# Nine of 24 modulation sums per layer kept in SBUF and summed over partitions at two later places of a two-layer diffusion trunk

## The chip, the cores and the metric

The kernel runs on one core of a Trainium2 chip. The metric is the device time of one execution in microseconds. The trace comes from one profiled execution. Engines are named as in the profile: PE is TensorE's matmuls, PEld its weight loads, DVE VectorE, ACT ScalarE, POOL GpSimd, SP SyncE. All data are f32; an f32 matmul shows in the trace as two passes, each a weight load and a matmul.

## The reference

Two layers of a trunk over 640 tokens (512 latent ones, conditioned by c, and 128 context ones, conditioned by c_ctx), with 1024 features. Cut to what the change touches:

```python
def adaln(cond, w, b):                      # w: 1024 x 6144
    m = jax.nn.silu(cond) @ w + b
    return jnp.split(m[:, None, :], 6, axis=-1)

def pre_mix(x, cond, lw):
    sh1, sc1, g1, sh2, sc2, g2 = adaln(cond, lw['w_ada'], lw['b_ada'])
    h = rmsnorm(x, lw['norm1_g']) * (1 + sc1) + sh1
    return split_cols(h @ lw['w_in']), (g1, sh2, sc2, g2)
...
# four mixers on the columns of h @ w_in, then
def merge_branches(branches, gates, w_branch, w_out):
    ...
    return jnp.sum(g * proj, axis=2) @ w_out
# x = x + g1 * merged; h = rmsnorm(x, norm2_g) * (1 + sc2) + sh2
# x = x + g2 * hier_moe(h, ...)             # top-1 of 4 groups, top-2 of 4 experts each
```

So each layer needs, for each of two conditions, a vector of 6144 modulation values, a product of a 1024-vector with a 1024 x 6144 matrix.

## The kernel before

Features lie on partitions: x and h are 8 tiles (kt) of 128 features x 640 tokens. Every engine runs its own program over the layers (a hardware loop of two turns), and the order of jobs is written out by a planner at build time, the same for all engines; they meet through counting semaphores. Weights come in pairs of 1 MB units into `ring`, which holds four pairs. SyncE issues the loads in the planner's order, each after the pair four places before it was read (`read_out`).

A layer goes: first norm; the input projection and mixer A (`hgrn`); attention and the other mixers; **merge**; **out**; second norm; router and sort of the tokens into 8 blocks by group (`sort`); the experts, block by block (`moe`, the last block as `moe_last`); `back`, which brings the rows to feature order and adds them to x; then the statistics of the next norm.

*Merge* has 32 steps, numbered 4 d + n for feature tile d and branch n. In each, PE computes a gate (8 k-tiles, 16 matmuls) and a projection (4 matmuls), both on line 667; ScalarE takes the sigmoid (L1160), VectorE the product with the projection and the addition to `merged` (L1408, L1410, L1412). *Out* has 8 jobs of 16 matmuls; the first waits for the last addition. VectorE adds each to x (L1394), ScalarE squares x (L1120), and PE sums the squares over partitions with a matrix of ones (`stats`, L659). ScalarE makes the reciprocal root (L1122, L1124), VectorE multiplies x by it, tile by tile (`norm_x`, L1382, two buffers), ScalarE applies scale and shift to h (`modulate`, L1132), and PE's `router` (L1059) takes each tile of h as it comes for the first 128 tokens, and then the other four groups of tokens. The transposes of h to token order follow (L794), then rank and total of the tokens in their groups (L800, L804), and the first block's gather by matmul (L809). VectorE computes the places in between (L1448 to L1489).

*The modulation sums.* Of the 48 units of 128 columns of w_ada, 16 (8 pairs) are done before the first layer or in the layer before, and in each layer 24 pairs follow, numbered q = 0 to 23: for q < 16 those of this layer's later part, for q >= 16 the first 8 pairs of the next layer. VectorE does the product: 16 accumulations of 128 x 256 per pair (`ada_op`, L1505 and L1507), 12 after each merge step, in all 32 steps. A sum is still spread over 128 partitions. PE adds it over partitions with 4 matmuls on one column of ones (`modulation`, L856), placed one step after the sum is complete (`summed_at(q) + 1`), and VectorE reads the 4 resulting columns from PSUM into `mod` one step later (`take_modulation`, L1521 with the bias for q < 16, L1526 without for the next layer's). Two sums are held at a time, in `o`, so VectorE begins sum q only after the modulation of q - 2:

```python
if n % 16 == 0:
    dve.wait_ge(ada_full.sem, ada_full.at(l, q - 1))
    dve.wait_ge(arrived[pair % RING].sem, ...)
```

`summed_at(q)` is (16 (q + 1) - 1) // 12. So the modulation of q = 15 stands behind step 22 and that of q = 21 behind step 30; that of q = 22 behind step 31, the last, and that of q = 23 behind the first out job.

Behind the last expert block GpSimd stores the block's result (L1963) and gathers all rows in token order (L1967); PE's `back` (L834) waits for them.

Of the kernel before, what the change touches and what calls it, by code (L numbers as in the profile page):

```python
# [58 lines left out]
HEAD_ORDER = [0, 2, 1, 3, 4, 6, 5, 7]  # L59
HEAD_SUMMED = [1, 3, 5, 7]  # L60
ADA_OPS = 12

UNIT = KT * P
RING = 4
# [249 lines left out]
        return sig.sem, 1  # L314


OWN_STEPS = {"act": (6, 0), "dve": (602, 0)}


def build(nc, A):  # L320
    ctx = ExitStack()
    with ctx:
# [6 lines left out]
        def counted(name, per_layer, start=0):  # L329
            return Counted(sem(name), per_layer, start)  # L330
# [80 lines left out]


        ada_sums = [view(o[:, :, :].rearrange("p a t -> p (a t)"), 4 * P * n, 2, 2 * P) for n in range(2)]

        fm_rows = fm[:, :, :].rearrange("p n t -> p (n t)")
        ex = [view(scr, 0, LEVELS, 2, P), view(odd, 0, LEVELS, 2, P)]
# [53 lines left out]
        mod_full = counted("mod_full", 2)  # L470
        sums_ready = counted("sums_ready", N_ADA)
        head_sums = sem("head_sums")
        ada_full = counted("ada_full", N_ADA, HEAD_PAIRS)
        ada_out = counted("ada_out", N_ADA, HEAD_PAIRS)
        sq_ready = counted("sq_ready", 2 * KT)
        sq_used = counted("sq_used", 2 * KT)
        rs_ready = counted("rs_ready", 2)
# [171 lines left out]
        def _(pe):  # L649
# [187 lines left out]
            def run_part(l, name):  # L837
                for k, j in enumerate(PARTS[name]):
                    run_job(l, START[name] + k, j)
                    if j.kind == "proj":  # L840
                        at = NB * j.arg[0] + j.arg[1]
                        for q in range(N_ADA):
                            if summed_at(q) + 1 == at:
                                modulation(l, q)
                    if j.kind == "out":
                        for q in range(N_ADA):
                            if summed_at(q) + 1 == NB * KT + j.arg:
                                modulation(l, q)

            def modulation(l, q):  # L850

                pe.wait_ge(sums_ready.sem, sums_ready.at(l, q + 1))
                pe.wait_ge(ada_out.sem, ada_out.at(l, q - 1))
                for a in range(2):
                    for w in range(2):
                        mm = pe.matmul(ps[:, 6 + q % 2, 2 * a + w:2 * a + w + 1], ada_sums[q % 2][:, w, a * P:(a + 1) * P],  # L856
                                       c("ones")[:, 0:1], start=True, stop=True)
                mm.then_inc(ada_full.sem, 1)

            def first_modulations(at, end):  # L860
# [208 lines left out]
            with pe.Fori(0, DEPTH) as l:  # L1069
                arrived_pairs.clear()  # L1070

                run_part(l, "hgrn_in")
                hgrn(l)
                attention(l)
                run_part(l, "merge")
                run_part(l, "out")
                stats(l, 1)
                router(l)
                run_part(l, "sort")
                seen = set(arrived_pairs)  # L1080
                pe.wait_ge(*out_of(l, START["moe"] - 1))
                alone(pe)
                with pe.Fori(0, NBLK - 1) as g:
                    arrived_pairs.clear()
                    for k, j in enumerate(PARTS["moe"]):
                        run_job(l, START["moe"] + k, j, g)
                arrived_pairs.clear()
                for k, j in enumerate(PARTS["moe_last"]):
                    run_job(l, START["moe"] + k, j, NBLK - 1)
                arrived_pairs |= seen  # L1090
                run_part(l, "back")
                stats(l + 1, 0)

# [253 lines left out]
        def _(dve):  # L1347
# [29 lines left out]
            def norm_x(l, k):  # L1377
                dve.wait_ge(rs_ready.sem, rs_ready.at(l, k + 1))
                for kt in range(KT):
                    if kt >= 2:  # L1380
                        dve.wait_ge(h_ready.sem, h_ready.at(l, k * KT + kt - 1))
                    dve.tensor_tensor(xn[:, kt % 2, :], x[:, kt, :], rs, ALU.mult).then_inc(*own.tell(xn_ready, xn_ready.at(l, k * KT + kt + 1)))  # L1382
# [109 lines left out]
            def ada_op(l, n):  # L1492

                q, k, w_ = n // 16, n % 16 // 2, n % 2
                pair = ADA_PAIR[q]
                if n % 16 == 0:
                    dve.wait_ge(ada_full.sem, ada_full.at(l, q - 1))
                    dve.wait_ge(arrived[pair % RING].sem, arrived[pair % RING].at(l, 16 * (pair // RING + 1)))
                    alone(dve)
                w = view(ring[:, pair % RING, :], 0, 2, KT, P)  # L1500
                acc = ada_sums[q % 2][:, w_, :].rearrange("p (u m) -> p u m", u=2)
                if w_ == 0:
                    dve.wait_ge(*own.last)
                if k == 0:
                    ins = dve.tensor_scalar(acc, w[:, :, k, :], cond[:, k, w_:w_ + 1], None, ALU.mult)  # L1505
                else:
                    ins = dve.scalar_tensor_tensor(out=acc, in0=w[:, :, k, :], scalar=cond[:, k, w_:w_ + 1],  # L1507
                                                   in1=acc, op0=ALU.mult, op1=ALU.add)
                if n % 16 == 15:
                    ins.then_inc(*own.tell(sums_ready, sums_ready.at(l, q + 1)))  # L1510
                else:
                    ins.then_inc(*own.step())

            def take_modulation(l, q):

                dve.wait_ge(ada_full.sem, ada_full.at(l, q + 1))
                sums_ = ps[:, 6 + q % 2, 0:4].rearrange("p (u w) -> p u w", w=2)
                if q < ADA_HERE:
                    i = HEAD_PAIRS + q
                    b = pb("b_ada")[:, 2 * i:2 * i + 2].unsqueeze(2).to_broadcast([P, 2, 2])  # L1520
                    dve.tensor_tensor(mod[:, 2 * i:2 * i + 2, :], sums_, b, ALU.add).then_inc(*own.tell(ada_out, ada_out.at(l, q + 1)))  # L1521
                    if i == 19:
                        gain(l, 1)
                else:
                    i = q - ADA_HERE
                    dve.tensor_copy(mod[:, 2 * i:2 * i + 2, :], sums_).then_inc(*own.tell(ada_out, ada_out.at(l, q + 1)))  # L1526

            def adas(l, at):

                for q in range(N_ADA):  # L1530
                    if summed_at(q) + 2 == at:
                        take_modulation(l, q)
                for n in range(ADA_OPS * at, min(ADA_OPS * (at + 1), 16 * N_ADA)):
                    ada_op(l, n)
# [338 lines left out]
            with dve.Fori(0, DEPTH) as l:  # L1873
# [25 lines left out]
                for part in ("merge", "out"):  # L1899
                    for k, j in enumerate(PARTS[part]):  # L1900
                        run_job(l, START[part] + k, j)
                        if j.kind == "proj":
                            adas(l, NB * j.arg[0] + j.arg[1])
                        if j.kind == "out" and j.arg < 2:
                            adas(l, NB * KT + j.arg)
                norm_x(l, 1)
                router(l)
                dve.wait_ge(*own.last)
# [1 line left out]
                with dve.Fori(0, NBLK - 1) as g:  # L1910
                    own.group(g)
                    block(l, g, PARTS["moe"])
                    own.end_group()
                block(l, NBLK - 1, PARTS["moe_last"])
                for k, j in enumerate(PARTS["back"]):
                    run_job(l, START["back"] + k, j)
                own.end_layer()
# [280 lines left out]
```

## Time and profile before

| | |
|---|---|
| median of 3 runs | 2601.32 us (2600.71 to 2601.56) |
| the profiled execution | 2601.23 us, of it span 2599.6 us |
| mean granted TensorE clock | 0.967 |
| PE busy | 2449.6 us, 94% of the span |
| DVE busy | 1078.5 us, 41% |
| ACT busy | 408.0 us, 16% |
| moved by DMA | 382.26 MB, 147 GB/s on average |

The span runs from the first to the last instruction of the core; the time of the execution holds a little more. Busy times count instructions on the engine itself, not waits.

### The profile page before, as it was taken

What the parts mean: (1) busy time and instruction counts of PE and PEld (TensorE: products, weight loads), DVE (VectorE), ACT (ScalarE), POOL (GpSimd) and SP (SyncE); (2) the same over time, 40 slices, a digit from 0 to 9 for tenths busy, and PEclk for the clock granted to TensorE, in tenths of its full rate; (3) what the DMA queues carried; (4) which work ended last, traced back from release to release, by engine and by line L of the source; (5) the groups of instructions that cost most, each with busy time, mean ns of one, the idle gap of its engine ahead of it and who ended that gap; (6) DMA issues with size and microseconds to landing.
All of it is one profiled execution on the core that took longest, in us unless ns stands there. A gap on an engine that the chain in (4) does not pass through costs nothing.

```text
span 2599.6 us, 36028 instructions
## 1 busy us (share of the span) xinstructions
PE 2449.6 (94%) x14028; PEld 1737.6 (67%) x14028; DVE 1078.5 (41%) x2233; ACT 408.0 (16%) x700; POOL 265.5 (10%) x415
## 2 busy tenths in 40 slices
PE   6999998999999889999789999899999998999994
PEld 5857775555555678888676666655555557888883
DVE  5657544655553121111165765545655512111112
ACT  2232242000000210000023223300000012000002
POOL 0045231000000010000002532200000001000000
PEclk8999998999999899999999999999999997999997
DMA  7310100333323058888721010023333312888882
GB/s 317 114 33 34 60 23 25 123 144 116 127 106 114 33 200 316 308 312 309 276 107 49 34 43 24 33 97 122 122 114 140 111 65 80 306 310 310 309 308 106
DMA packets 59174, 382.26 MB, mean 147 GB/s; under 512 B 7152, under 2 KB 9632, under 8 KB 18336
## 3 DMA queue, kind: packets, MB, share of 16 engines
q1 hardware_dynamic: 47376, 338.19, 37.1%
q0 software_dynamic: 7872, 30.48, 3.3%
q10 hardware_dynamic: 3792, 11.78, 1.2%
q8 instruction: 87, 1.43, 0.2%
q14 instruction: 47, 0.39, 0.1%
HBM read 363.10 MB, written 21.53 MB: 148 GB/s over the span
## 4 chain that ended last, share of the span: by engine, by line
PE 92%; DVE 3%; issue 2%; ACT 2%; DMA 1%; POOL 0%; DVEq 0%; ACTq 0%; POOLq 0%
PE ps L667 35%; PE ps L821 18%; PE ps L828 9%; PE ps L685 4%; PE ps L713 3%; PE ps L773 3%; PE ps L942 3%; PE ps L659 2%; PE ps L1013 2%; PE ps L856 1%; PE ps L766 1%; PE ps L690 1%; PE ps L1059 1%; PE ps L1027 1%; PE ps L879 1%
## 5 line engine op out<-in xcount | busy, mean ns | idle before, releaser
L667 PE MATMUL ps<-h_sb,ring_sb 128*128 128x512 f32 (+1 forms) x2304 | 639.6, 436 | 0.0
L667 PEld LDWEIGHTS ps<-h_sb,ring_sb 128*128 128x128 f32 x2304 | 354.3, 192 | 276.4 <-issue 276.3
L821 PEld LDWEIGHTS ps<-scr_sb,ring_sb 128*128 128x128 f32 x4096 | 467.3, 192 | 33.4 <-issue 33.4
L821 PE MATMUL ps<-scr_sb,ring_sb 128*128 128x128 f32 x4096 | 467.9, 275 | 3.4 <-ACT scr_sb L1166 3.4
L1507 DVE SCALAR_TENSOR_TENSOR o_sb<-ring_sb,cond_sb,o_sb 128x256 f32<-128x256 f32 x672 | 296.0, 482 | 11.9
L828 PE MATMUL ps<-ring_sb,scr_sb 128*128 128x512 f32 x512 | 231.9, 596 | 1.2 <-DVE scr_sb L1421 1.2
L1433 DVE SCALAR_TENSOR_TENSOR fm_sb<-ps,cs_sb,fm_sb 128x1024 f32 (+1 forms) x48 | 61.6, 1284 | 288.5 <-PE ps L828 288.5
L828 PEld LDWEIGHTS ps<-ring_sb,scr_sb 128*128 128x128 f32 x512 | 92.4, 190 | 95.5 <-issue 93.9
L1160 ACT ACTIVATE scr_sb<-ps 128x640 f32<-128x640 f32 x64 | 45.0, 703 | 684.3 <-PE ps L667 684.3
L667 PE MATMUL ps<-tmr_sb,ring_sb 128*128 128x512 f32 (+1 forms) x512 | 139.5, 435 | 2.2 <-DVE tmr_sb L1412 2.2
L1410 DVE TENSOR_TENSOR scr_sb<-ps,scr_sb 128x640 f32<-128x640 f32 x48 | 39.6, 825 | 225.3 <-PE ps L667 225.3
L667 PEld LDWEIGHTS ps<-tmr_sb,ring_sb 128*128 128x128 f32 x512 | 77.6, 191 | 63.5 <-issue 61.1
L685 PE MATMUL ps<-h_sb,ring_sb 128*128 128x512 f32 x256 | 118.4, 605 | 0.0
L1421 DVE TENSOR_TENSOR scr_sb<-ps,scr_sb 128x256 f32<-128x256 f32 x64 | 27.2, 425 | 213.2 <-PE ps L821 213.2
L1934 POOL DMA_INDIRECT slot_rows<-tmr_sb,place_row_sb x10 | 9.8, 981 | 998.3 <-DVE place_row_sb L1485 995.8
L1174 ACT ACTIVATE scr_sb<-ps 128x256 f32<-128x256 f32 x64 | 24.5, 383 | 533.2 <-PE ps L821 533.2
L2003 POOL TENSOR_TENSOR scr_sb<-scr_sb,rinv_sb 128x1280 f32<-128x1280 f32 (+3 forms) x40 | 75.6, 1889 | 228.9 <-DVE rinv_sb L1747 228.9
L1394 DVE SCALAR_TENSOR_TENSOR x_sb<-ps,mod_sb,x_sb 128x512 f32<-128x512 f32 x64 | 31.5, 546 | 149.4 <-PE ps L667 115.4
L1617 DVE COPY_PREDICATED scr_sb<-msk_sb,ps 128x256 f32<-128x256 uint8 x140 | 73.2, 523 | 45.2 <-PE ps L936 22.2
L713 PE MATMUL ps<-ring_sb,h_sb 128*128 128x256 f32 (+1 forms) x448 | 88.5, 355 | 0.0
L713 PEld LDWEIGHTS ps<-ring_sb,h_sb 128*128 128x128 f32 x448 | 75.9, 195 | 8.8 <-issue 1.0
L685 PEld LDWEIGHTS ps<-h_sb,ring_sb 128*128 128x128 f32 x256 | 46.1, 190 | 48.9 <-issue 45.9
(260 smaller groups left out, 2635.4 us busy)
## 6 DMA issues: line engine op xcount, KB each, us to landing
ring_sb<-ws SPq DMA_DIRECT2D x312, 1024.0 KB, 4.9
slot_y<-fm_sb POOLq DMA_DIRECT2D x16, 512.0 KB, 5.8
tmr_sb<-slot_rows POOLq DMA_DIRECT2D x14, 512.0 KB, 4.5
lpa_sb<-lpa ACTq DMA_DIRECT2D x2, 2562.0 KB, 9.1
slot_rows<-zeros POOLq DMA_DIRECT2D x8, 512.0 KB, 8.5
tmr_sb<-wb SPq DMA_DIRECT2D x8, 512.0 KB, 5.7
scr_sb<-wb SPq DMA_DIRECT2D x8, 512.0 KB, 5.9
x_sb<-xT ACTq DMA_DIRECT2D x1, 2560.0 KB, 19.6
```

What stands on the lines that cost most here:

```text
L659: mm = pe.matmul(ps[:, b, 0:hi_ - lo], c("ones"), nsq[:, kt % 2, lo:hi_], start=(kt == 0), stop=(kt == KT - 1))
L667: mm = pe.matmul(dst[:, lo:hi_], w(k), src(k, lo, hi_), start=(k == 0), stop=(k == n_k - 1))
L685: mm = pe.matmul(ps[:, 6, :], w[:, k, :], h[:, k, 0:LAT], start=(k == 0), stop=(k == KT - 1))
L713: mm = pe.matmul(ps[:, 7, (m // KT) * wide:(m // KT + 1) * wide], h[:, k, i * P:(i + 1) * P], w[:, k, :], start=(k == 0), stop=(k == KT - 1))
L773: mm = pe.matmul(dst[:, (i - i0) * wide:(i - i0 + 1) * wide], h[:, k, i * P:(i + 1) * P], w[:, k, :], start=(k == 0), stop=(k == KT - 1))
L821: mm = pe.matmul(dst[:, ft * P:(ft + 1) * P], w[:, k, :], hb[:, k, :], start=(k == 0), stop=(k == KT - 1))
L828: mm = pe.matmul(dst[:, lo:lo + 512], ab[:, j.arg % 2, ft, :], w[:, ft, lo:lo + 512], start=(ft == 0), stop=(ft == 1))
L942: mm = pe.matmul(ps[:, score_bank(k, par), c0:c0 + HD].rearrange("p (n h) -> p n h", h=half), ex[v][rows, lev, a, :], q[:, :, 1 - d, :], s ...
L1433: dve.scalar_tensor_tensor(out=y, in0=slot(n), scalar=cs[:, g, e:e + 1], in1=y, op0=ALU.mult, op1=ALU.add).then_inc(*own.tell(*out_at(l, n ...
L1507: ins = dve.scalar_tensor_tensor(out=acc, in0=w[:, :, k, :], scalar=cond[:, k, w_:w_ + 1], in1=acc, op0=ALU.mult, op1=ALU.add)
L1617: ins = dve.copy_predicated(dst, m, both[:, :, c0:c0 + HD].rearrange("p e (n h) -> p e n h", h=half))
L2003: pool.tensor_tensor(p_, p_, rinv[:, w % 3, :].unsqueeze(2).to_broadcast([P, 2, n]), ALU.mult).then_inc(att_p.sem, 1)
```

## The change

Of the 24 sums of a layer, q = 15 to 23 no longer share the two buffers in `o`. Each gets its own place: five in slots of `fm` that are read for the last time before merge (HOG, HOG+1, NAK, NAK+1, SK), four in `odd`. VectorE's accumulations stay in their steps; for these sums the wait for an older modulation is dropped. PE adds q = 15 to 19 over partitions behind the second norm's statistics, ahead of the router (`kept_modulations(l, 0)`, 20 matmuls into PSUM bank 7), and q = 20 to 23 behind the last expert block, ahead of `back` (`kept_modulations(l, 1)`, 16 matmuls into bank 6). VectorE reads the first group inside `norm_x` of the second norm, ahead of the sixth tile (`take_kept(l, 0)`, two instructions), and the second behind the last block (`take_kept(l, 1)`, one). The modulations of q = 0 to 14 are as before.

```diff
+ADA_KEPT = (15, 20, 24)
...
+        ada_kept = [view(fm[:, :, :].rearrange("p n t -> p (n t)"), slot_ * T, 2, 2 * P)
+                    for slot_ in (HOG, HOG + 1, NAK, NAK + 1, SK)] + [view(odd, 4 * P * n, 2, 2 * P) for n in range(4)]
+        def sums_of(q):
+            return ada_sums[q % 2] if q < ADA_KEPT[0] else ada_kept[q - ADA_KEPT[0]]
...
                     if j.kind == "proj":
                         at = NB * j.arg[0] + j.arg[1]
-                        for q in range(N_ADA):
+                        for q in range(ADA_KEPT[0]):
                             if summed_at(q) + 1 == at:
                                 modulation(l, q)
-                    if j.kind == "out":
-                        for q in range(N_ADA):
-                            if summed_at(q) + 1 == NB * KT + j.arg:
-                                modulation(l, q)
...
+            def kept_modulations(l, k):
+                first_q, end_q = ADA_KEPT[k], ADA_KEPT[k + 1]
+                pe.wait_ge(sums_ready.sem, sums_ready.at(l, end_q))
+                for q in range(first_q, end_q):
+                    for a in range(2):
+                        for w in range(2):
+                            at = 4 * (q - first_q) + 2 * a + w
+                            mm = pe.matmul(ps[:, 7 - k, at:at + 1], sums_of(q)[:, w, a * P:(a + 1) * P],
+                                           c("ones")[:, 0:1], start=True, stop=True)
+                mm.then_inc(ada_full.sem, 1)
...
                 stats(l, 1)
+                pe.wait_ge(ada_out.sem, ada_out.at(l, ADA_KEPT[0]))
+                kept_modulations(l, 0)
                 router(l)
...
                 arrived_pairs |= seen
+                kept_modulations(l, 1)
                 run_part(l, "back")
...
             def norm_x(l, k):
                 dve.wait_ge(rs_ready.sem, rs_ready.at(l, k + 1))
                 for kt in range(KT):
+                    if k == 1 and kt == 5:
+                        take_kept(l, 0)
                     if kt >= 2:
                         dve.wait_ge(h_ready.sem, h_ready.at(l, k * KT + kt - 1))
...
                 if n % 16 == 0:
-                    dve.wait_ge(ada_full.sem, ada_full.at(l, q - 1))
+                    if q < ADA_KEPT[0]:
+                        dve.wait_ge(ada_full.sem, ada_full.at(l, q - 1))
...
-                acc = ada_sums[q % 2][:, w_, :].rearrange("p (u m) -> p u m", u=2)
+                acc = sums_of(q)[:, w_, :].rearrange("p (u m) -> p u m", u=2)
...
+            def take_kept(l, k):
+                first_q, end_q = ADA_KEPT[k], ADA_KEPT[k + 1]
+                dve.wait_ge(ada_full.sem, ada_full.at(l, ADA_KEPT[0] + k + 1))
+                n_here = max(0, ADA_HERE - first_q)
+                src = ps[:, 7 - k, 0:4 * (end_q - first_q)].rearrange("p (u w) -> p u w", w=2)
+                if n_here:
+                    i = HEAD_PAIRS + first_q
+                    b = pb("b_ada")[:, 2 * i:2 * (i + n_here)].unsqueeze(2).to_broadcast([P, 2 * n_here, 2])
+                    dve.tensor_tensor(mod[:, 2 * i:2 * (i + n_here), :], src[:, 0:2 * n_here, :], b, ALU.add)\
+                       .then_inc(*own.step())
+                i = first_q + n_here - ADA_HERE
+                dve.tensor_copy(mod[:, 2 * i:2 * (end_q - ADA_HERE), :], src[:, 2 * n_here:, :])\
+                   .then_inc(*own.tell(ada_out, ada_out.at(l, ADA_KEPT[0] + k + 1)))
...
-                for q in range(N_ADA):
+                for q in range(ADA_KEPT[0]):
                     if summed_at(q) + 2 == at:
                         take_modulation(l, q)
...
                 block(l, NBLK - 1, PARTS["moe_last"])
+                take_kept(l, 1)
                 for k, j in enumerate(PARTS["back"]):
```

## Rows read from the trace of the kernel before

**Rows 1.** The page: busy time and share of each engine; the chain's shares by engine.

```profile
PE 2449.6 (94%) x14028; PEld 1737.6 (67%) x14028; DVE 1078.5 (41%) x2233; ACT 408.0 (16%) x700; POOL 265.5 (10%) x415
...
PE 92%; DVE 3%; issue 2%; ACT 2%; DMA 1%; POOL 0%; DVEq 0%; ACTq 0%; POOLq 0%
```

**Rows 2.** The chain, layer one, merge to first expert: start us, us, what.

```profile
708.70 0.79 PE ps L856 x8
...
720.41 0.79 PE ps L856 x8
...
742.94 0.79 PE ps L856 x8
...
801.58 0.84 DVE tmr_sb L1412
802.46 8.92 PE ps L667 x32
...
812.17 60.68 PE ps L667 x224
872.85 8.69 PE ps L659 x32
...
936.71 10.98 PE ps L821 x96
```

**Rows 3.** The waits, all engines, 690 to 875 us: total, times, longest.

```profile
DVE scr_sb L1410 <- PE ps L667: 37.0, 8, 5.6
...
PE ps L667 <- DVE tmr_sb L1412: 1.1, 1, 1.1
```

**Rows 4.** The timeline of merge, layer one: start, us, instructions; [idle time before].

```profile
710.43 0.15 DVE L1521 TENSOR_TENSOR mod_sb<-ps,lpc_sb 128x4 f32<-128x4 f32 x1
710.62 5.46 DVE L1507 SCALAR_TENSOR_TENSOR o_sb<-ring_sb,cond_sb,o_sb 128x256 f32<-128x256 f32 x12
...
789.01 0.82 DVE L1410 TENSOR_TENSOR scr_sb<-ps,scr_sb 128x640 f32<-128x640 f32 x1 [3.83 <-PE ps L667]
...
800.43 0.95 PE L856 MATMUL ps<-cst_sb,o_sb 128*128 128x1 f32 x8
800.72 0.83 DVE L1410 TENSOR_TENSOR scr_sb<-ps,scr_sb 128x640 f32<-128x640 f32 x1 [4.79 <-PE ps L667]
```

**Rows 5.** The timeline around the second norm and the router, layer one.

```profile
885.33 0.40 PE L1059 MATMUL ps<-lpc_sb,h_sb 128*128 128x20 f32 x2 [3.80 <-ACT h_sb L1132]
...
888.58 0.83 DVE L1382 TENSOR_TENSOR scr_sb<-x_sb,scr_sb 128x640 f32<-128x640 f32 x1 [0.26 <-ACT h_sb L1132]
...
892.96 14.27 PE L1059 MATMUL ps<-lpc_sb,h_sb 128*128 128x20 f32 x66 [0.47 <-ACT h_sb L1132]
...
914.04 3.51 PE L800 MATMUL ps<-rt_sb,cst_sb 128*128 128x4 f32 x30 [0.18 <-ACT tmr_sb L1163]
```

**Rows 6.** The timeline from the last expert block to the back jobs, layer one.

```profile
1286.96 1.28 DVE L1433 SCALAR_TENSOR_TENSOR fm_sb<-ps,cs_sb,fm_sb 128x1024 f32<-128x1024 f32 x1 [3.88 <-PE ps L828]
...
1303.64 4.26 PE L834 MATMUL ps<-cst_sb,tmr_sb 128*128 128x128 f32 x20 [16.81 <-DMA tmr_sb<-slot_y,place_row_sb]
```

**Rows 7.** The chain of layer two, at places of rows 2.

```profile
2062.89 8.92 PE ps L667 x32
...
2072.59 60.68 PE ps L667 x224
...
2153.39 14.27 PE ps L1059 x66
```

**Rows 8.** Stretches: length, busy (x) by engine, PEclk (1.00 is 2.4 GHz), DMA.

```profile
886.50:887.00 0.50, 0.32 (x2) 0.21 (x2) 0.50 (x1) 0.50 (x2) 0.00 (x0) 0.82 0.00 0
...
893.00:908.00 15.00, 15.00 (x71) 15.00 (x72) 0.66 (x4) 0.00 (x0) 0.00 (x0) 0.50 0.00 0
...
917.50:918.00 0.50, 0.50 (x5) 0.50 (x4) 0.18 (x1) 0.00 (x0) 0.00 (x0) 0.54 0.00 0
```

**Rows 9.** The timeline of the first expert in layer two.

```profile
2198.34 1.94 PE L821 MATMUL ps<-scr_sb,ring_sb 128*128 128x128 f32 x15 [1.66 <-ACT scr_sb L1166]
```

More of the change, by code:

```diff
@@ L314, in tell @@
         return sig.sem, 1
-OWN_STEPS = {"act": (6, 0), "dve": (602, 0)}
+OWN_STEPS = {"act": (6, 0), "dve": (603, 0)}
 def build(nc, A):
@@ L472, in build @@
         head_sums = sem("head_sums")
-        ada_full = counted("ada_full", N_ADA, HEAD_PAIRS)
-        ada_out = counted("ada_out", N_ADA, HEAD_PAIRS)
+        ada_full = counted("ada_full", ADA_KEPT[0] + 2, HEAD_PAIRS)
+        ada_out = counted("ada_out", ADA_KEPT[0] + 2, HEAD_PAIRS)
         sq_ready = counted("sq_ready", 2 * KT)
@@ L1517, in take_modulation @@
                 sums_ = ps[:, 6 + q % 2, 0:4].rearrange("p (u w) -> p u w", w=2)
[L1518 to L1526, printed above, removed]
+                i = HEAD_PAIRS + q
+                b = pb("b_ada")[:, 2 * i:2 * i + 2].unsqueeze(2).to_broadcast([P, 2, 2])
+                dve.tensor_tensor(mod[:, 2 * i:2 * i + 2, :], sums_, b, ALU.add).then_inc(*own.tell(ada_out, ada_out.at(l, q + 1)))
+                if i == 19:
+                    gain(l, 1)
+            def take_kept(l, k):
[11 more added lines that the diff above has]
+                   .then_inc(*own.tell(ada_out, ada_out.at(l, ADA_KEPT[0] + k + 1)))
             def adas(l, at):
-                for q in range(N_ADA):
+                for q in range(ADA_KEPT[0]):
                     if summed_at(q) + 2 == at:
@@ L1903, in _ @@
                             adas(l, NB * j.arg[0] + j.arg[1])
-                        if j.kind == "out" and j.arg < 2:
-                            adas(l, NB * KT + j.arg)
                 norm_x(l, 1)
```

## The prediction

> **What bounds the kernel now.** I read the page first: PE is busy for 94% of the span and carries 92% of the chain of work that ended last, nearly all of it on PE's own lines [rows 1]. So a PE instruction taken out of a stage in which PE runs without a break is worth its full time, and one put where PE waits is worth nothing, until the wait is used up. The question is only which of the two holds at each place that the change touches.
>
> The modulation sums lie in the merge stage. In the chain of this stage [rows 2] the reader is to see a regular beat: a gate and a projection (40 passes of L667, two passes to an f32 matmul), then the 8 passes of one modulation (L856), and the next gate at once. One step with a modulation lasts 720.41 - 708.70 = 11.71 us; two steps with one modulation last 742.94 - 720.41 = 22.53. A step without one is therefore 10.82 us, and a modulation costs 0.89 us, a little above the 0.79 that its piece of the chain shows.
>
> The waits of the stage [rows 3] say who has room. PE's only wait before the statistics is one of 1.1 us for VectorE, ahead of the first output job; none of them is in front of L856, so the sums are there when PE comes. VectorE waits for PE in every step, and no wait of the list is one for a transfer. The timeline of VectorE gives the size: 3.83 to 4.79 us idle before its next product, where 12 accumulations take 5.46 us [rows 4]. Merge is PE's, with VectorE some 4 us per step behind the limit.
>
> Then the two places to which work goes. Behind the second norm's statistics PE ends its last pass at 881.54 [rows 2] and has its first router pass at 885.33; up to 892.96 it gets one pair of passes per (892.96 - 885.33) / 7 = 1.09 us, as ScalarE finishes one of the 8 tiles of h after another [rows 5]. Behind the last expert block PE stands idle for 16.81 us, until the gathered rows have landed at 1303.64 [rows 6].
>
> **What leaves merge.** Per layer nine modulations, q = 15 to 23, each 4 matmuls or 8 passes. A modulation is issued one step after its sum is complete, which puts q = 15 to 21 behind steps 22, 23, 24, 26, 27, 28 and 30 (two of them are the L856 rows at 720.41 and 742.94 [rows 2]), q = 22 behind the last step, and q = 23 behind the first output job.
> - q = 15 to 21: PE-bound steps, 7 x 0.89 = 6.23 us.
> - q = 22 gives nothing. It runs at 800.43 for 0.95 us, inside the time in which the first output job waits for the last product and addition of VectorE (0.83 and 0.84 us, 800.72 to 802.42) [rows 2, 4]. Without it PE idles there for some 1.9 us instead of 1.1.
> - q = 23: the first output job and the modulation take 812.17 - 802.46 = 9.71 us, an output job without one 60.68 / 7 = 8.67 [rows 2]. The difference of 1.04 holds 0.25 us of filling the pipeline at 802.46 (8.92 against 8.67), which stays. So the price lies between 0.79 and 0.89; I take 0.84.
>
> That is 7.07 us per layer. The second layer has the same beat, the same hidden q = 22 and the same q = 23 [rows 7], so 14.14 us in all.
>
> **What stays in merge.** VectorE still does all 384 accumulations per layer, in the same steps; nine of its reads of 0.15 us go, and so does the wait for the older sum's buffer, which cost nothing. Its destination is now fm or odd instead of o. No row has these accumulations with another destination; the nearest, one into fm of 128x1024 in 1.28 us [rows 6], is 1.25 ns per element, less than the 5.46 / (12 x 256) = 1.78 of L1507, so I take no change. A step that is 0.89 us shorter leaves VectorE at least 3.83 - 0.89 = 2.9 us of room. SP's transfers keep their order: each still waits for the sum of its pair or for a gate, and those come no later against PE's steps. SP and POOL issue nothing new.
>
> **What comes behind the statistics.** q = 15 to 19 are 20 matmuls, 40 passes. At the beat of merge they take 40 x 0.79 / 8 = 3.95 us, from 881.54 to 885.5, where the first router pair waits for h until 885.33. A pair takes 0.40 us, and seven of them stand before the last tile of h at 892.96, so PE has more than 4 us to catch up. So PE hides them. The cover is ScalarE's and VectorE's norm, 11.4 us from the last pass to 892.96; without it the 40 passes would cost 4 us per layer. The other bound is the lower clock. The granted clock fell from 1.00 to 0.50 (2.4 to 1.2 GHz) at some 886.8, about 5.3 us after the last pass of the statistics [rows 8]; at 0.50 a router pass takes 14.27 / 66 = 0.216 us [rows 5]. All 40 at that price would be 8.65 us and end at 890.2.
>
> VectorE's take of these five sums stands in the norm, ahead of its wait for the sixth tile. It is queued between two products of the loop that feeds ScalarE. The sixth product starts at 888.58, after 0.26 us of idle time, and lasts 0.83 us [rows 5]. The take is two small reads of PSUM, each like L1521, after whose start the next instruction comes 0.19 us later [rows 4]: 0.38 us against 0.26. So the sixth product is some 0.12 us late, and ScalarE, which works without a pause on the tiles, is late by up to as much. I take 0.1 us per layer. The lower bound is nothing. The upper one is PE at 0.50 for all 40 passes: the take then ends at 890.6, 2.0 us after the product's start of before, 4 us in two layers.
>
> **What comes behind the last expert block.** 16 matmuls, 32 passes: 3.2 us at the higher clock, 6.9 at the lower, from 1303.64 - 16.81 = 1286.83, so done by 1294 at the latest. VectorE's take, one small read, is followed in its queue by the residual of the first back job, which needs PE's transposes of 1303.64 and later. The store of the block and the gather do not touch PE [rows 6]. Cost nothing; the cover is the rest of the 16.81 us, and layer two runs the same instructions.
>
> **A rule against the rows.** In the norm's gap PE now works where it stood still. The clock nevertheless stays at 0.50 for the whole of 893 to 908, with PE busy 15.00 of 15.00 us on router passes, and it falls to 0.50 at about 917.5 in the midst of the passes of L800 and L804 [rows 5, 8]; so a run of such small matmuls has neither raised nor held it in this trace, and I count nothing for the clock. The Trainium skill, "TensorE: Matmul & The Clock Gate" (section "Why this matters for your kernels"), advises against idle gaps between bursts of matmuls, because an idle gap sends the clock back to its lower level. By that rule the filled gap would keep the router fast, and the sum would be that of the first rival below; by the rows it stays as it is.
>
> **The sum.** 14.14 - 0.2 = 13.9 us. The profiled execution took 2601.23 us beside its span of 2599.6, and the median of the runs is 2601.32, so the two agree within 0.1 us. 2601.23 - 13.9 = **2587.3 us**, 0.54% less. A difference of 0.2%, 5.2 us, is about what a measurement of this kernel can tell from no change.
>
> **Rivals.**
> 1. The clock stays up through the router. The 66 router passes would take about the 0.117 us of L800's passes, which mostly ran at 1.00 (3.51 / 30) [rows 5, 8]: 7.7 instead of 14.27 us, 6.6 us less per layer, and a time of about 2574. For it: PE goes straight on after the statistics. Against it: the two stretches above.
> 2. Part of the gain does not arrive. Merge is refilled by four transfers in flight, and each needs a release by VectorE or PE; if a pair came late, or if the take in the norm waited for PE at 0.50 (4 us), 2589 to 2596. Against it: no wait for a transfer in the stage [rows 3].
> 3. Nothing changes: PE would have to wait at the end of merge for what it saves. VectorE is the only candidate, with 4.79 us idle before the last product; for a loss of all 7 us of a layer its 11 last steps would each have to lose that room and 0.6 us more. About 2596 to 2606.
> 4. Slower: the accumulations into fm and odd run against PE's reads of fm. VectorE then becomes the bound of the last 11 steps. It decides once an accumulation has lost the room of some 3.5 us per step, 0.29 us over its 0.455; for 5.2 us over the time of before it must further lose 19.1 us in 22 steps, 0.87 per step, 0.07 each: an accumulation of 0.82 us. The time would be 2607 or more. Against it: the fm row above.
>
> **How the numbers follow.** I give the forecast 0.83, rival one 0.04, rival two 0.06, rival three 0.04 and rival four 0.03. Faster by over 0.2% (below 2596.1): 0.83 + 0.04 + 0.06 = 0.93; within 0.2%: 0.04; slower: 0.03. For the range: the same instructions from the router's dense part to the first expert take 936.71 - 892.96 = 43.75 us in layer one and 2198.34 - 2153.39 = 44.95 in layer two [rows 2, 7, 9], with the clock's changes at other places among them. All of this stage moves in time, so I allow 1.2 us per layer to either side, 2.4 in all, with the 0.2 of the take below and more of rival two above: 2584.6 to 2591.0.
>
> **What would show it.** Merge: steps of 10.82 us without exception from step 22 on, and the first output job some 6.2 us earlier against the start of merge. The first output job still waiting for VectorE, by about 1.9 us. 40 small passes between the statistics and the first router pair, ended before 886 to 887. Products of the norm 1.09 us apart, the sixth at most 0.2 later. The router's dense part still 14.3 us at a clock of 0.50. 32 small passes behind the last block, with the back jobs as far behind the block's end as before. The prediction is wrong if router passes run near 0.11 us, if VectorE's idle time in merge is gone, or if a wait for a transfer appears there.

## The result and the profile after

| | before | after |
|---|---|---|
| median of 5 runs | 2601.32 us | 2587.31 us (2583.07 to 2589.50) |
| the profiled execution | 2601.23 us | 2583.07 us, the fastest of the five |
| its span | 2599.6 us | 2581.4 us |
| ratio of the runs | | 0.9944, interval 0.9930 to 0.9959 |

The kernel is faster by 14.0 us, and the forecast was 2587.3. The one execution whose trace we have is 18.2 us shorter, so the trace must not be read as if all of it came from the change. The chain of layer one after the change (start, us, what) shows the stage that was forecast; L859 is the modulation, L674 the products, L1430 and L1432 VectorE's product and addition, L666 the statistics, L1074 the router:

```profile
660.39 0.79 PE ps L859 x8
661.18 10.92 PE ps L674 x40
672.11 0.79 PE ps L859 x8
672.89 119.10 PE ps L674 x440
...
792.11 0.83 DVE scr_sb L1430
...
792.97 0.84 DVE tmr_sb L1432
...
793.85 69.49 PE ps L674 x256
863.34 8.70 PE ps L666 x32
...
883.46 14.27 PE ps L1074 x66
```

Where a modulation stood behind seven of eleven steps [rows 2], PE now goes through 440 passes without a break: 119.10 / 11 = 10.83 us per step, the beat that was worked out. The eight output jobs take 69.49 us in one piece. From the first modulation of the layer to the end of the statistics it was 414.28 us and is 407.14, in both layers: 7.14 us each.

The waits of all engines from 680 to 862 us (total, times, longest) name the same waits as [rows 3], none of them for a transfer. VectorE's longest wait is still 5.6 us; PE's wait ahead of the output jobs went from 1.1 to 1.9 us:

```profile
DVE scr_sb L1430 <- PE ps L674: 38.4, 9, 5.6
...
PE ps L674 <- DVE tmr_sb L1432: 1.9, 1, 1.9
```

The timeline behind the statistics, against [rows 5] (L871 is the group of kept modulations, L1402 the norm's products, L1554 and L1557 VectorE's take):

```profile
871.86 5.45 PE L871 MATMUL ps<-cst_sb,fm_sb 128*128 128x1 f32 x40
...
877.17 1.45 PE L1074 MATMUL ps<-lpc_sb,h_sb 128*128 128x20 f32 x6
877.98 0.82 DVE L1402 TENSOR_TENSOR scr_sb<-x_sb,scr_sb 128x640 f32<-128x640 f32 x1 [0.26 <-ACT h_sb L1150]
878.73 0.15 DVE L1554 TENSOR_TENSOR mod_sb<-ps,lpc_sb 128x4 f32<-128x4 f32 x1
878.80 0.16 DVE L1557 COPY mod_sb<-ps 128x16 f32<-128x16 f32 x1
879.08 0.83 DVE L1402 TENSOR_TENSOR scr_sb<-x_sb,scr_sb 128x640 f32<-128x640 f32 x1
```

The 40 passes took 5.45 us, 5.31 from their start to that of the router's passes, and not 3.95. The stretches of this time (length, busy by engine, PEclk, DMA) say why: the clock fell while they ran, some 3.2 us behind the statistics.

```profile
874.00:876.00 2.00, 2.00 (x17) 2.00 (x16) 1.41 (x3) 1.43 (x3) 0.00 (x0) 0.81 0.00 0
876.00:877.00 1.00, 1.00 (x7) 1.00 (x6) 0.73 (x2) 1.00 (x3) 0.00 (x0) 0.50 0.00 0
```

PE's first router pass comes 877.17 - 872.04 = 5.13 us behind the statistics where it was 3.79 before [rows 2, 5], 1.3 us later, and PE has caught up before the last tile of h. The two small reads start 0.07 us apart, the sixth product follows the fifth at 1.10 us, and the last tile of h comes 883.46 - 872.04 = 11.42 us behind the statistics. Before, it was 892.96 - 881.54 = 11.42 [rows 2, 5].

The timeline behind the last expert block, against [rows 6]:

```profile
1277.45 3.63 PE L871 MATMUL ps<-cst_sb,odd_sb 128*128 128x1 f32 x32
1277.74 1.28 DVE L1453 SCALAR_TENSOR_TENSOR fm_sb<-ps,cs_sb,fm_sb 128x1024 f32<-128x1024 f32 x1 [3.88 <-PE ps L835]
...
1294.37 4.54 PE L841 MATMUL ps<-cst_sb,tmr_sb 128*128 128x128 f32 x20 [13.29 <-DMA tmr_sb<-slot_y,place_row_sb]
```

The back jobs start 16.63 us behind the start of VectorE's last addition; before it was 16.68. Of PE's 16.81 us of idle time 13.29 are left.

The 18.20 us of the two traces add up as follows, stage by stage: up to the first modulation of layer one 2.36; merge, output and statistics 7.14; router 0.00; sort -0.27; experts to the first modulation of layer two 0.85; merge, output and statistics 7.14; router 0.01; sort 0.93; the rest 0.04. The two stages that lost modulations hold 14.28 of it.

### The profile page after: what moved, and what is told of

Read it like the earlier page. It is cut to its first block, busy times and chain, and to the rows that moved or that the text cites. A ratio compares the mean times of both kernels' runs of the same rounds, so it can differ in the third digit from the quotient of the medians.

```text
span 2581.4 us, 36042 instructions
## 1 busy us (share of the span) xinstructions
PE 2446.4 (95%) x14028; PEld 1736.6 (67%) x14028; DVE 1077.7 (42%) x2221; ACT 408.2 (16%) x700; POOL 265.5 (10%) x415
## 4 chain that ended last, share of the span: by engine, by line
PE 92%; DVE 3%; issue 2%; ACT 2%; DMA 1%; POOL 0%; DVEq 0%; ACTq 0%; POOLq 0%
PE ps L674 35%; PE ps L828 18%; PE ps L835 9%; PE ps L692 5%; PE ps L720 3%; PE ps L780 3%; PE ps L957 3%; PE ps L666 2%; PE ps L1028 2%; PE ps L773 1%; PE ps L697 1%; PE ps L1074 1%; PE ps L1042 1%; PE ps L894 1%; PE ps L816 1%
## 5 line engine op out<-in xcount | busy, mean ns | idle before, releaser
L674 PE MATMUL ps<-h_sb,ring_sb 128*128 128x512 f32 (+1 forms) x2304 | 636.8, 435 | 0.0
L674 PEld LDWEIGHTS ps<-h_sb,ring_sb 128*128 128x128 f32 x2304 | 353.3, 191 | 275.8 <-issue 275.7
L1528 DVE SCALAR_TENSOR_TENSOR o_sb<-ring_sb,cond_sb,o_sb 128x256 f32<-128x256 f32 x420 | 185.0, 482 | 7.5
L674 PE MATMUL ps<-tmr_sb,ring_sb 128*128 128x512 f32 (+1 forms) x512 | 139.0, 434 | 3.7 <-DVE tmr_sb L1432 3.7
L1430 DVE TENSOR_TENSOR scr_sb<-ps,scr_sb 128x640 f32<-128x640 f32 x48 | 39.6, 825 | 217.0 <-PE ps L674 217.0
L674 PEld LDWEIGHTS ps<-tmr_sb,ring_sb 128*128 128x128 f32 x512 | 77.4, 191 | 65.3 <-issue 61.2
```

The source lines that it names most:

```text
L674: mm = pe.matmul(dst[:, lo:hi_], w(k), src(k, lo, hi_), start=(k == 0), stop=(k == n_k - 1))
```

## The experiments

All times are medians in us, each beside runs of the kernel before on the same chip, which lay at 2601.2 to 2602.1. The diffs are shortened; their comments stand for code that is left out here. "Merge" stands for the time from the first modulation of a layer to the end of the statistics.

**again**: the changed kernel, unchanged.

> The changed kernel once more, as a reference on the same chip. The theory (each modulation of q = 15 to 21 and 23 cost 0.84 to 0.89 us on PE's path in merge, and the 36 matmuls cost nothing at their new places): 2587 us, steps of 10.82 us in the last eleven of merge, 11.4 us from the end of the second statistics to the last tile of h, router at a granted clock of 0.50 in 14.27 us. The rival that the profile of the changed kernel suggests (its span is 18.2 us shorter, not 14): there is a second gain outside merge, and the time lies near 2583.

2587.69 us (five runs, 2586.66 to 2588.95; ratio 0.9947, 0.9933 to 0.9960). The first modulation of layer one comes at 467.14, as in the trace of before, so the 2.36 us were not the change's. Merge is 407.14 in layer one and 408.82 in layer two. The difference lies in the output jobs, in the chain and the stretches of layer two:

```profile
2049.73 71.17 PE ps L674 x256
```

```profile
2049.70:2051.00 1.30, 1.27 (x4) 0.79 (x5) 1.25 (x3) 0.00 (x0) 0.00 (x0) 0.88 0.05 19
2051.00:2052.00 1.00, 1.00 (x4) 0.48 (x4) 0.96 (x4) 0.00 (x0) 0.00 (x0) 0.50 0.00 0
...
2053.00:2054.00 1.00, 1.00 (x4) 0.58 (x3) 0.96 (x3) 0.00 (x0) 0.00 (x0) 0.50 0.00 0
2054.00:2055.00 1.00, 1.00 (x5) 0.61 (x4) 0.96 (x3) 0.00 (x0) 0.00 (x0) 0.95 0.00 0
```

The output jobs run without a pause, but at 1.2 GHz from about 2050.7 to 2054.1, and lose 1.68 us. No wait shows it; only the granted clock does. I come back to it with q22_back and before_again.

**own_places**: the buffers without the move; against the changed kernel it comes to this:

```diff
-                kept_modulations(l, 0)
-                kept_modulations(l, 1)
+    # modulation(l, q) for all 24 at summed_at(q) + 1, reading sums_of(q)
```

> One part alone: the nine sums have places of their own and VectorE no longer waits for an older modulation, but PE adds them over partitions at the old steps. The theory: nothing gained, 2601 us, steps with a modulation 11.71 us. The rival (the gain came from the wait that VectorE lost and the free buffers): most of the 14 us, 2587 to 2592, with steps below 11.71 us.

2601.87 us (ratio 1.0000, 0.9991 to 1.0009). Merge is 414.28 us in both layers, and its chain has the old beat:

```profile
787.11 0.79 PE ps L864 x8
787.89 10.94 PE ps L675 x40
...
800.68 8.92 PE ps L675 x32
809.60 0.79 PE ps L864 x8
810.38 60.68 PE ps L675 x224
```

Own places and the dropped wait are worth nothing by themselves. They are what allows the move, and the whole gain is the move. It also settles that an accumulation into fm or odd costs what one into o did: twelve of them take 5.46 us with either destination, as before [rows 4].

**left_out**: 34 of the 36 kept matmuls of a layer not done, so that the modulation values are not the right ones.

```diff
-                for q in range(first_q, end_q):
-                    for a in range(2):
-                        for w in range(2):
+                for q in range(end_q - 1, end_q):
+                    for a in range(1, 2):
+                        for w in range(1, 2):
```

> Of each kept group only the last matmul is done; the other 34 of 36 per layer are left out, and VectorE reads what lies in PSUM. The theory (the passes are hidden at both places): 2587 us, within 1 us of the changed kernel; 11.4 us from the statistics to the last tile of h and the same wait ahead of the back jobs, at most 0.1 us less per layer for the sixth product of the norm. The rival (the passes in the gap hold or move the clock): router at another clock than in the changed kernel, and more than 3 us of difference. The rival (the passes are not hidden): up to 7 us per layer less, 2573.

2589.16 us (ratio 0.9952, 0.9938 to 0.9965), no less than the changed kernel. From the statistics to the end of the router it is 25.68 and 25.70 us, with the passes 25.69 and 25.68. The timeline of PE, layer one:

```profile
877.09 0.28 PE L871 MATMUL ps<-cst_sb,fm_sb 128*128 128x1 f32 x2
881.06 0.61 PE L1074 MATMUL ps<-lpc_sb,h_sb 128*128 128x20 f32 x2 [3.69 <-ACT h_sb L1150]
```

Without them PE stands idle for 3.69 us, as before. Behind the last block the back jobs start 16.62 and 16.97 us behind VectorE's last addition, with the passes 16.63 and 16.51. The kept passes are free at both places, and they change nothing in the router.

The stretches of the gap also show what the passes do to the clock:

```profile
879.70:880.70 1.00, 0.00 (x0) 0.00 (x0) 0.75 (x2) 0.89 (x2) 0.00 (x0) 0.91 0.00 0
```

Here PE is idle when the clock falls, at about 880.5, 3.2 us behind the statistics; in the changed kernel PE is busy with the passes, and it falls 3.2 us behind them too. With an idle gap this distance lies between 2.1 and 5.4 us in the traces of before, before_again, own_places, left_out and behind_router, with the passes in it between 2.2 and 3.2 in after and again. The passes did not hold the clock up.

**behind_router**: the first group without its cover.

```diff
-                kept_modulations(l, 0)
                 router(l)
+                kept_modulations(l, 0)
# VectorE: take_kept(l, 0) behind the router's results
```

> The first group stands behind the router's last matmul instead of ahead of its first, and VectorE reads it behind the router's results; the cover of the norm is gone. The theory: 40 passes on PE's path at the clock of the router's end, 0.216 us each at 0.50, so 8.65 us per layer, and 2604 us; 3.95 us per layer and 2595 if the clock is 1.00 there. The rival (these passes cost next to nothing anywhere outside merge): 2587.

2605.54 us, slower than before (ratio 1.0014, 1.0005 to 1.0023). The chain:

```profile
885.30 14.27 PE ps L1074 x66
899.57 8.50 PE ps L871 x40
908.07 5.24 PE ps L801 x24
```

40 passes at 0.213 us. From the end of the router to the first expert it is 38.63 and 37.86 us, against 29.75 in the changed kernel. The same passes cost nothing 25.7 us earlier, ahead of the router, and more than all the gain of the change here, because the clock is at 0.50 and nothing covers them.

**q22_back**: q = 22 alone back behind the last step of merge.

> The changed kernel with q = 22 alone back at its old place, behind the last step of merge. The theory (this modulation ran while the first output job waited for VectorE, so that it cost nothing): 2587.5 us, the output jobs start as far behind the last step as in the changed kernel, and PE waits there 1.1 us instead of 1.9. The rival (every modulation in merge costs its 0.89 us): 2589.3 us, and the first output job 0.8 to 0.9 us later against the last step.

2589.34 us (ratio 0.9952, 0.9938 to 0.9966). The timeline shows what was claimed of q = 22:

```profile
794.99 0.95 PE L867 MATMUL ps<-cst_sb,odd_sb 128*128 128x1 f32 x8
795.28 0.82 DVE L1438 TENSOR_TENSOR scr_sb<-ps,scr_sb 128x640 f32<-128x640 f32 x1 [3.90 <-PE ps L681]
...
797.02 8.22 PE L681 MATMUL ps<-tmr_sb,ring_sb 128*128 128x512 f32 x22 [1.08 <-DVE tmr_sb L1440]
```

The output jobs start 1.74 us behind the start of VectorE's product, in the changed kernel too (793.85 - 792.11). So it is free there. The median is that of the rival, though the interval of the ratio holds the 2587.5 us of the theory as well. In the trace merge is 408.82 us in both layers: the output jobs take 71.18 and 71.17 us, with the clock at 0.50 for 3 us in layer one:

```profile
798.50:801.50 3.00, 3.00 (x6) 1.44 (x6) 2.89 (x7) 0.00 (x0) 0.00 (x0) 0.50 0.00 0
```

The extra time of the trace thus has another cause than the rival said.

**twelve**: q = 12 to 14 kept too, behind the last block.

```diff
+    # 12, 13, 14: view(scr, 3584 + 4 * P * n, 2, 2 * P)
+KEPT_GROUPS = ((15, 16, 17, 18, 19), (12, 13, 14, 20, 21, 22, 23))
```

> Three more sums, q = 12 to 14, are kept (in scr) and added over partitions behind the last expert block, 56 passes there instead of 32. The theory: 3 x 0.89 us per layer less on PE's path and nothing at the new place, 5.3 us in all, 2582.3 us; the wait ahead of the back jobs ends as before. The rival (the gap behind the last block is used up, or the move only pays while VectorE has room): 2587 us or more.

2584.76 us (ratio 0.9937, 0.9923 to 0.9951), 2.9 us below again instead of 5.3. The chain has the steps as expected and the output jobs not:

```profile
627.76 162.37 PE ps L681 x600
...
791.98 71.18 PE ps L681 x256
```

162.37 / 15 = 10.82 us per step. Merge is 406.14 us in both layers: 3 x 0.89 below 407.14 would be 404.47, and 1.67 us were lost to the clock in the output jobs of each. The seven kept modulations are hidden: from the first expert to the end of the next statistics it is 383.85 us, 384.01 in the changed kernel.

**fourteen**: as twelve, with q = 10 and 11 behind the last step of merge.

```diff
+    # 10, 11: view(lpa, 4 * P * n, 2, 2 * P); both modulations behind step 31
```

> As twelve, and q = 10 and 11 are kept too (in lpa) and added over partitions behind the last step of merge, where PE waits 1.9 us for VectorE. The theory: 2 x 0.89 us per layer less in the steps, and 16 passes of 1.6 us fit into the wait; 3.6 us less than twelve, 2578.7 us, with the output jobs starting as far behind the last step as in the changed kernel. The rival (the wait does not hold two): 0.1 to 1.7 us per layer given back, 2579 to 2582.

2577.52 us (ratio 0.9908, 0.9892 to 0.9923). The timeline:

```profile
789.73 1.84 PE L867 MATMUL ps<-cst_sb,lpa_sb 128*128 128x1 f32 x16
...
791.76 13.68 PE L681 MATMUL ps<-tmr_sb,ring_sb 128*128 128x512 f32 x49 [0.18 <-DVE tmr_sb L1440]
```

Both fit, and 0.18 us of the wait is left. Merge is 402.66 and 402.76 us (407.14 - 5 x 0.89 = 402.69), and the output jobs take 69.49 us in both layers.

**before_again**: the kernel before, one more profile.

> The kernel before once more, for its profile. In 7 of 12 layers of the kernels in which PE idles 1.9 us ahead of the first output job, the output stage is 1.68 us longer, with a granted clock of 0.50 for some 3 us in it; in six layers with 0.2 us of idle time never; with 1.1 us never in the kernel before and in own_places (four layers), but in both layers of q22_back. If it is the longer idle time that lets the clock fall: 60.68 us for the seven output jobs in both layers and no stretch below 1.00 there. If 1.1 us can do it too: a stretch at 0.50 behind the first output job's start in one or both layers, and a sum of merge and output above 414.28 us.

One execution of 2602.59 us. The seven output jobs take 60.68 us in both layers, merge 414.28 in both, and the clock stays at 1.00. Over all traces, the layers whose output jobs ran at 0.50 for a while:

| PE's idle time ahead of the first output job | kernels | layers |
|---|---|---|
| 1.9 us | after, again, left_out, behind_router, twelve, tiles | 7 of 12 |
| 1.1 us, q = 22 ahead of it | before, before_again, own_places | 0 of 6 |
| 1.1 us, q = 22 ahead of it | q22_back | 2 of 2 |
| 0.2 us | fourteen, fourteen_tiles, warm, warm_half | 0 of 8 |

So the changed kernel has a place at which the clock falls in some executions, 1.68 us per layer each time. It was not seen in six layers with the old order, nor in the eight in which two modulations fill the wait. That taking q = 22 out of the wait opened it is not shown: in q22_back q = 22 stands there again, after the same idle time as before, and the clock fell in both layers. One thing that q22_back and before do not share is the eleven steps ahead of it, with seven modulations among them in before and none in q22_back. The chips differ too: of the fourteen layers of the first and third rows, both of after kept the clock, three of six fell on the chip of again, left_out and behind_router, and all six on that of twelve, tiles and q22_back, where before_again, fourteen and warm_half kept it. What decides is open.

**tiles**: the router in the order in which the tiles of h come.

```diff
-                for i in range(TILES):
-                    for k in range(KT):
-                        if i == 0:
-                            pe.wait_ge(h_ready.sem, h_ready.at(l, KT + k + 1))
+                for k in range(KT):
+                    pe.wait_ge(h_ready.sem, h_ready.at(l, KT + k + 1))
+                    for i in range(TILES):
```

> The changed kernel with the router's 40 matmuls in another order: all five groups of tokens of a tile of h as soon as that tile is ready, instead of the first group alone and the other four at the end. It uses the rest of the same gap. The theory (small passes neither hold nor raise the clock): the clock falls to 0.50 at about the same time, 10 passes of 0.216 us per tile make PE the bound, and the router ends some 17 us behind its first pass, 5 us earlier than in the changed kernel, 2577 us. The rival (a filled gap holds the clock at 1.00): 10 passes of 0.108 us keep up with the 1.09 us per tile, the router ends about 1 us behind the last tile, 13 us earlier per layer, 2561 us.

2582.48 us (ratio 0.9929, 0.9916 to 0.9943). The timeline, and the stretches behind the statistics:

```profile
874.35 5.54 PE L871 MATMUL ps<-cst_sb,fm_sb 128*128 128x1 f32 x40
...
879.75 17.23 PE L1073 MATMUL ps<-lpc_sb,h_sb 128*128 128x20 f32 x80
```

```profile
876.00:878.00 2.00, 2.00 (x18) 2.00 (x18) 1.56 (x2) 1.05 (x3) 0.00 (x0) 0.91 0.00 0
878.00:880.00 2.00, 2.00 (x11) 2.00 (x11) 1.44 (x2) 2.00 (x5) 0.00 (x0) 0.50 0.00 0
880.00:882.00 2.00, 2.00 (x11) 2.00 (x11) 1.62 (x5) 2.00 (x5) 0.00 (x0) 0.50 0.00 0
```

PE has no gap at all here, and the clock falls all the same, at about 877.6, while the kept modulations run. So it was not an idle gap that sent the clock down here: PE was busy for 2.00 of 2.00 us. The Trainium skill, "TensorE: Matmul & The Clock Gate" (section "Why this matters for your kernels"), advises against idle gaps because they send the clock back to its lower level. Read as if the lack of a gap were enough, it would have kept the clock up here; in this trace it was not enough, and the measurement decides. The router ends 22.48 us behind the statistics instead of 25.69: 3.2 us less per layer, not 5, since its first pass waits for the 5.4 us of kept passes. Both output stages of this trace also lost 1.68 us to the clock.

**fourteen_tiles**: both.

> Both moves that paid, in one kernel: fourteen sums kept (as in fourteen) and the router tile by tile (as in tiles). The theory (they lie in different stages and add): 2577.5 - 5.2 = 2572.3 us, with the router ending 22.5 us behind the statistics, as in tiles, and the output jobs starting 0.2 us behind VectorE's last addition. The rival (they share a gap, so that one gain is lost): 2575 to 2578.

2574.61 us (ratio 0.9894, 0.9878 to 0.9911). Merge is 402.66 and 402.67 us, and from the statistics to the first expert it is 52.41 and 52.09, against 55.56 and 55.14 in fourteen: the two moves add in their stages. The medians differ by 2.9 us where the stages differ by 6.2. The two traces differ by 3.4 us, and the rest of the 6.2 lies in stages that neither move touches: the first modulation of layer one comes 1.04 us later than in fourteen, and from the first expert to the first modulation of layer two it takes 1.63 us more. Over all traces these two vary by some 3.5 us each (464.90 to 468.45, and 790.1 to 793.7), so the sum of the two moves in the whole time is not shown, only in their stages.

**warm** and **warm_half**: wide matmuls that nobody reads, among the kept modulations and the router's tiles.

```diff
+            def wide():
+                pe.matmul(ps[:, 0, :], c("ones"), c("cos"), start=True, stop=True)
...
+                    wide()        # warm_half: if k % 2 == 0
                     for i in range(TILES):
```

> As fourteen_tiles, with 13 more matmuls of 128x512 per layer whose results nobody reads: one ahead of each of the five modulations behind the statistics and one ahead of each tile of the router. A test of the rule that a filled gap keeps the clock up, since in tiles the clock fell although PE had no gap at all. If the clock stays at 1.00: 5 x 0.43 us and 3.95 us behind the statistics, then 8 x (1.08 + 0.43) us, so the router ends 18.3 us behind the statistics instead of 22.5, and the time is 2564 us. If it falls all the same: 8 x (2.16 + 0.87) us for the router and 2579 us or more, slower than fourteen_tiles.

2572.62 us (ratio 0.9888, 0.9872 to 0.9905). The stretches of layer two say that the clock stayed up:

```profile
2116.00:2124.00 8.00, 8.00 (x46) 5.61 (x45) 4.04 (x5) 6.87 (x12) 0.00 (x0) 1.00 0.00 0
2124.00:2132.00 8.00, 8.00 (x51) 6.09 (x50) 2.54 (x5) 3.59 (x7) 0.00 (x0) 1.00 0.01 2
2132.00:2140.00 8.00, 8.00 (x51) 6.09 (x51) 0.00 (x0) 0.00 (x0) 0.00 (x0) 1.00 0.00 0
```

But each wide matmul costs 0.97 us, not the 0.43 that I had taken, which is that of one of its two passes (chain of layer two):

```profile
2137.57 1.02 PE ps L1088 x10
2138.59 0.95 PE ps L873 x2
2139.55 1.02 PE ps L1088 x10
```

A tile of the router falls from 2.14 to 1.02 us and the filler takes most of it: from the statistics to the first expert 52.3 us, as in fourteen_tiles.

> As warm, with 7 of the 13 idle matmuls of 128x512: ahead of the first, third and fifth modulation behind the statistics and ahead of every second tile of the router. In warm the clock stayed at 1.00 through the router, but each such matmul took 0.97 us, and the gain was spent on them. If half of them still hold the clock: 6 x 0.97 = 5.8 us less per layer, the router ends some 19 us behind the statistics instead of 24.5, and the time is 2561 us. If half do not hold it: the router at 0.50, 17.1 us and 4 x 1.9 more, 2576 us or more.

2586.49 us (ratio 0.9945, 0.9931 to 0.9959), some 10 us over the least that was expected if half of them did not hold the clock. With seven of them it stayed up until about 880.9 in layer one, through all the kept passes behind the statistics and the first tiles of the router, and fell at 2123.4 in layer two, among the kept passes; from there on a pass costs about double. From the statistics to the first expert it is 54.9 and 61.8 us, 12.2 us more than in fourteen_tiles in both layers together:

```profile
2122.00:2124.00 2.00, 2.00 (x14) 1.49 (x14) 1.53 (x2) 2.00 (x5) 0.00 (x0) 0.84 0.00 0
2124.00:2126.00 2.00, 2.00 (x9) 1.48 (x7) 0.82 (x1) 2.00 (x5) 0.00 (x0) 0.50 0.00 0
```

The best of the kernels tried are warm and fourteen_tiles, 2572.6 and 2574.6 us, not told apart by their intervals; fourteen_tiles has nothing in it that is done for the clock alone.

## Why the time came out as forecast, and which steps missed

- **The price in merge.** 7.07 us per layer were forecast, 7.14 measured. Steps without a modulation are 10.82 to 10.83 us, as worked out from the difference of beats. q = 23 was the one term taken too low: the eight output jobs with it took 872.85 - 802.46 = 70.39 us [rows 2] and take 69.49 without, 0.90 us, just above its upper bound of 0.89.
- **q = 22 for nothing.** Right as to PE's path (q22_back). The sum had no term for the clock in the output jobs: "Without it PE idles there for some 1.9 us instead of 1.1" was costed at nothing, and in 7 of 12 layers with that idle time the clock fell behind it and took 1.68 us back. It happened in neither layer of the trace of the changed kernel, but it explains why twelve fell short in its trace. Whether the longer idle time is the cause is open.
- **What stays in merge.** Right: own_places is 1.0000, and no wait for a transfer appeared in the changed kernel.
- **The kept passes behind the statistics.** Hidden, as forecast (left_out), though they took 5.3 us and not 3.95, because the clock fell during them, 3.2 us behind the statistics, and not behind them, at the 5.3 us read from the trace of before. The slack held the difference. The price without the cover was right too (behind_router, 8.50 us against 8.65).
- **The sixth product.** Forecast 0.1 us per layer; the last tile of h comes 11.42 us behind the statistics before and after, so nothing was lost. The two reads start 0.07 us apart, not 0.19 each; in the code the second does not wait for the first.
- **The clock.** Small passes did not hold it in after and again, nor in tiles, even without a gap, and the router's dense part ran at 0.50 for its 14.27 us as before. Rival one is thereby out for this change. The clock can be held in this gap by wide matmuls (warm), at a price.
- **The range.** Its lower end, by the terms given, is 2587.3 - 2.4 - 0.2 = 2584.7 us, not 2584.6; nothing hangs on the difference.
- **The profile of the changed kernel** alone would have misled: 3.9 of its 18.2 us lie in the stages ahead of merge, the experts and the sort, and the runs as a whole do not show them (14.0 us, and 14.4 in again).

That the median fell on the forecast within 0.1 us is partly luck: the terms that were off (0.14 us of merge and 0.2 us of the norm too little gain, the clock in the output jobs too much) are of opposite sign, and the scatter of the runs, 2583.07 to 2589.50, is wider than any of them.

## What to carry to other kernels

Price a small instruction on a full engine by the difference of two beats, with and without it, not by its own duration: 0.89 against 0.79 us here. Before moving it, find the wait that hides it and the clock at that place: the same 40 passes cost nothing ahead of the router and 8.5 us behind it. And a wait that is emptied is not always free: look at the granted clock in the work that follows. Other work that is due can go into such a wait, as in fourteen, where the clock stayed up in all layers seen; that the filling did it is not shown.

## What the runs showed of the hardware that was not expected

- After a wait of 1.9 us, and in q22_back of 1.1, the granted clock can fall while PE is already busy again with wide products: in again it was 1.00 before the output jobs of layer two began at 2049.73, and 0.50 from 2051 to 2054. It came in 7 of 12 layers with a wait of 1.9 us, 1.68 us each time, in 2 of 8 with one of 1.1 us, and in 0 of 8 with one of 0.2 us.
- While PE was busy without a gap on matmuls of 128x1 the clock fell from 1.00 to 0.50 (tiles, at 877.6), and it stayed there through the 17.1 us of 128x20 that followed; in warm, with 13 matmuls of 128x512 among them, it stayed at 1.00, in warm_half, with 7, it fell at 880.9 in layer one and 2123.4 in layer two.
